# First block of a decoder-trunk kernel: four value tiles ahead of the key panels, and half of the first x unit on another DMA queue

## The chip, the cores and the metric

The kernel runs on all eight NeuronCores of one Trainium2 chip, with no exchange between them. The metric is the device time of the slowest core, in microseconds. A core has a matrix engine (TensorE, PE in the profile), a vector engine (VectorE, DVE), an activation engine (ScalarE, ACT), GpSimd (POOL) and a queue processor (SyncE, SP). Each engine runs its own list of instructions in order, and engines wait for one another by semaphores. PSUM, into which TensorE writes, has eight banks of 512 fp32 columns.

## The reference, cut to what matters

One layer over 2048 tokens of width 1024. Around the change only the input projection of the mLSTM mixer matters:

```python
h = rmsnorm(x, g_mix_pre)
proj = h @ w_in
k = silu(causal_depthwise_conv(proj[..., keys], conv_qk))   # 4 heads of 128
v = proj[..., values]                                         # 4 heads of 128
gates = proj[..., gates] + b_gate                             # 4 input and 4 forget gates
hm = mlstm_heads(q, k, v, gates[..., :4], log_sigmoid(gates[..., 4:]))
```

The rest (pooling mixer, output projection, cross-attention into 256 memory tokens, SwiGLU feed-forward, each with a residual) follows afterwards and is not touched.

## The kernel before

Each core owns 256 tokens, but needs the mLSTM state of all tokens ahead of them. So it computes keys, values and gates of a window of 2048 tokens that ends with its own, in four blocks of 512 tokens (`BLOCKS`), each of four token tiles (`BT`). Products are taken as three matmuls of split operands: every fp32 unit is rounded by ScalarE to a high part (`hi`), and VectorE makes the low part (`lo`) by subtraction. `three` and `value_step` issue high x high, high x low and low x high.

**Units and their stream.** Everything that is loaded comes as units of about 512 KB (128 partitions x 1024 numbers) in the order of the list `STREAM`. SyncE issues them into a ring of four staging buffers (`raw`, `RAW = 4`): unit n may be issued once unit n - 4 has been split by VectorE and, for x, squared by ScalarE. `advance(to)` on ScalarE makes the high parts (and the squares of an x unit), `advance(to)` on VectorE the low parts (and adds the squares up). The first two units are fetched and split in halves (`first_units`). Before, the stream begins w_v 0, x 0, w_k 0, w_v 1, x 1, w_k 1 and so on: unit `w_k` j holds rows 2j and 2j+1 of all four key panels, gathered from four places of the tensor. Behind these twelve units come x 4 to x 15.

**The first block on TensorE.** `first_panels` walks over four pairs of k-steps. For each it does two value tiles (24 matmuls of 264 and 256 columns) and then three of the four key panels (18 matmuls of 512 columns). The two value tiles hold banks 2 to 5 (`v_bank`), the three key panels banks 0, 1 and 6 (`k_bank`), and the sums of squares bank 7 (`ss_bank`). Then `spread_rs(0)` turns the 512 factors of the norm into rows, and value tiles 2 and 3 and key panel 3 follow.

**What follows a tile or a panel.** `guess` (ScalarE) and `newton` (VectorE) make 1/rms out of the sums of squares. `keep_values` (ScalarE) takes a value tile out of PSUM and signals `v_out`. `spread_out` (ScalarE) copies the spread factors and signals `rs_out`. `key_panel` (VectorE) multiplies a key panel by them, which frees its bank (`k_out`), and convolves it (`conv_done`); `silu_panel` (ScalarE) then applies SiLU. `log_gates` (VectorE) prepares the gates and in its middle waits for `softplus` from `soft_gates` (ScalarE). `weigh`, `decay_weights`, `turn_gates`, `turn_columns` make the decay weights of a block. `keys(b, h)` on TensorE waits until panel n - 2 has been taken out (`k_out` of n - 1), as panels share two banks. `values(b, i)` waits until x unit 4b + 3 has been split.

The order of all this is written out by hand in each engine's list.

Of the kernel before, what the change touches and what calls it, by code (L numbers as in the profile page):

```python
# [13 lines left out]
ACT = mybir.ActivationFunctionType  # L14
# [5 lines left out]
P = 128  # L20
SEQ = 2048
D = 1024
KT = D // P
# [49 lines left out]
for kk in range(4):  # L73
    STREAM += [("w_v", kk), ("x", kk), ("w_k", kk)]
STREAM += [("x", j) for j in range(4, 16)] + [("mem", 0), ("mem", 1)]
# [7 lines left out]
def width(n):  # L83
    return 2 * VW if STREAM[n][0] == "w_v" else UNIT
# [48 lines left out]
def program(nc, t):  # L133
    with ExitStack() as es:
# [153 lines left out]
        WQ_BANK = M0, M1, 2, 3  # L288
        v_bank = lambda n: VB + 2 * (n % 2)
        k_bank = lambda n: M0 if n == 2 else KB + n % 2  # L290
        ss_bank = lambda n: (M1, KB, M0, M0, M0)[n]

        def parts(n):

            name, j = STREAM[n]
            data = raw[:, n % RAW, 0:width(n)]
            if name == "w_k":
                at = slice(2 * j * P, 2 * (j + 1) * P)
                return data.rearrange("p (h n) -> p h n", h=HEADS), [w_slots[:, :, low, at] for low in range(2)]
            return data, [slot(slot_of(n), low)[:, 0:width(n)] for low in range(2)]  # L300
# [11 lines left out]
        @block.sync  # L312
        def _(sp):

            for n in range(2):
                name, j = STREAM[n]
                sp.dma_start(raw[:, n, 0:width(n) // 2], t[name][j][:, 0:width(n) // 2]).then_inc(ld_first[n], 16)
            for n in range(2):
                name, j = STREAM[n]
                sp.dma_start(raw[:, n, width(n) // 2:width(n)], t[name][j][:, width(n) // 2:]).then_inc(ld[n], 16)  # L320
            for n in range(2, len(STREAM)):
                name, j = STREAM[n]
                if n >= RAW:

                    sp.wait_ge(*split_done(n - RAW))
                    if STREAM[n - RAW] in SQUARED:
                        sp.wait_ge(squared, SQUARED.index(STREAM[n - RAW]) + 1)
                at = slice(2 * j * P, 2 * (j + 1) * P)
                source = t[name][:, :, at].rearrange("h p n -> p h n") if name == "w_k" else t[name][j]
                sp.dma_start(parts(n)[0], source).then_inc(ld[n % RAW], 16)  # L330
# [78 lines left out]
        def _(pe):  # L409
# [33 lines left out]
            def first_panels():  # L443

                for kk in range(4):
                    for k in (2 * kk, 2 * kk + 1):
                        pe.wait_ge(first_lo, 2) if k == 0 else ready(AT["x", kk])
                        for i in range(2):
                            ins = value_step(0, i, k)
                            if k == KT - 1:  # L450
                                ins.then_inc(v_done, 1)
                    ready(AT["w_k", kk])
                    if kk == 3:
                        sum_squares(0)
                    for k in (2 * kk, 2 * kk + 1):
                        for h in range(3):
                            ins = three(ps[:, k_bank(h)], panel_w(K_SLOT + h, k),
                                        [xcols(0, k, low, 0, BLK) for low in range(2)], k == 0, k == KT - 1)
                            if k == KT - 1:
                                ins.then_inc(k_done, 1)  # L460

            def keys(b, h):

                n = HEADS * b + h
                pe.wait_ge(k_out, n - 1)
                if b and h < 2:

                    pe.wait_ge(kn_ready, BT * b - 1 + h)
                for k in range(KT):
                    if b and h == HEADS - 1 and k == KT // 2:  # L470
                        sum_squares(b + 1)
                    ins = three(ps[:, k_bank(n)], panel_w(K_SLOT + h, k),
                                [xcols(b, k, low, 0, BLK) for low in range(2)], k == 0, k == KT - 1)
                ins.then_inc(k_done, 1)
# [31 lines left out]
            def sum_squares(n):  # L506

                pe.wait_ge(summed, n + 1)
                if n > 1:

                    pe.wait_ge(arg_ready, n)
                for i in range(BT if n < BLOCKS else 2):
                    ins = nc.tensor.matmul(ps[:, ss_bank(n), i:i + 1], square_space[:, 0, i * P:(i + 1) * P], ones[:],  # L513
                                           start=True, stop=True)
                ins.then_inc(ss_done, 1)

            def spread_rs(n):

                pe.wait_ge(rs_ready, n + 1)
                if n:  # L520

                    pe.wait_ge(arg_ready, n)
                for i in range(BT if n < BLOCKS else 2):
                    col = rs[:, BT * n + i:BT * n + i + 1] if n < BLOCKS else m_rs[:, i:i + 1]
                    ins = nc.tensor.matmul(ps[:, M1, i * P:(i + 1) * P], col.to_broadcast([P, P]), ident[:],  # L525
                                           start=True, stop=True)
                ins.then_inc(rs_spread, 1)

            def turn_gates(b):
# [4 lines left out]
                if b:  # L534
                    pe.wait_ge(state_ready, b)
                else:
                    pe.wait_ge(k_out, 3)
                for i in range(BT):
# [23 lines left out]

            pe.wait_ge(consts, 7)
            first_panels()
            spread_rs(0)
            values(0, 2)
            values(0, 3)
            keys(0, 3)
            for b in range(1, BLOCKS):
                values(b, 0)  # L570
                if b > 1:
                    spread_rs(b)
                    turn_columns(b - 1)
                values(b, 1)
                if b == 1:
                    turn_gates(0)
                values(b, 2)
                if b == 1:
# [321 lines left out]
        def _(act):  # L900
# [38 lines left out]
            def guess(n):  # L939
                act.wait_ge(ss_done, n + 1)  # L940
                m = BT if n < BLOCKS else 2
                rsqrt_start(nc, own, rs_y0[:, 0:m], ps[:, ss_bank(n), 0:m], 1.0 / D, EPS).then_inc(rs_guess, 1)

# [36 lines left out]
            def first_tap(p):  # L980
# [4 lines left out]
                                     scale=taps[:, p, 0:1]).then_inc(tap_ready, 1)  # L985

            act.dma_start(columns[:], t["columns"]).then_inc(ld_small, 16)
            act.preload_act_table_set(LOG_EXP)
            act.wait_ge(ld_small, 16)
            first_units()  # L990
            square(1)
            advance(12)
            guess(0)
            keep_values(0, 0)
            spread_out(0)
            keep_values(0, 1)
            advance(13)
            act.preload_act_table(ACT.Silu)
            silu_panel(0)
            advance(14)  # L1000
            keep_values(0, 2)
            advance(15)
            silu_panel(1)
            advance(16)
            keep_values(0, 3)
            act.preload_act_table_set(LOG_EXP)
            advance(17)
            guess(1)

# [10 lines left out]

            soft_gates(0)
            keep_values(1, 0)
            act.preload_act_table(ACT.Silu)
            silu_panel(2)
            silu_panel(3)
            act.preload_act_table_set(LOG_EXP)
            keep_values(1, 1)
            advance(18)
            decay_weights(0)
            keep_values(1, 2)  # L1030
# [206 lines left out]
        def _(dve):  # L1237
# [49 lines left out]
            def newton(n):  # L1287
                dve.wait_ge(rs_guess, n + 1)
                m = BT if n < BLOCKS else 2
                to = rs[:, BT * n:BT * n + m] if n < BLOCKS else m_rs[:]  # L1290
                rsqrt_end(nc, own, to, rs_y0[:, 0:m], ps[:, ss_bank(n), 0:m], rs_tmp[:, 0:m], 1.0 / D, EPS).then_inc(rs_ready, 1)

# [99 lines left out]

            first_units()
            advance(12)
            newton(0)
            dve.wait_ge(consts, 7)
            key_panel(0, 0)
            advance(13)
            key_panel(0, 1)
            advance(16)  # L1400
            key_panel(0, 2)
            newton(1)
            log_gates(0)
            key_panel(0, 3)
            advance(17)
            weigh(0)
            for b in range(1, BLOCKS):
# [396 lines left out]
```

## Time and profile before

| what | value |
|---|---|
| median of 3 runs | 606.78 us (604.51 to 607.44) |
| the profiled execution, its own time | 606.65 us |
| its longest core span (core 2, the one the page shows) | 604.8 us |
| spans of the eight cores | 600.3 to 604.8 us |
| TensorE busy | 586.3 us, 97% of the span |
| VectorE busy | 422.6 us, 70% |
| ScalarE busy | 297.4 us, 49% |
| the chain that ended last | 90% TensorE, 6% VectorE, 2% DMA |

A span runs from the first to the last instruction of a core. The timeline lists instructions with start, duration, and in brackets how long the engine had been idle and what ended that. Matmuls overlap: the distance from one start to the next is what one costs, not the duration shown.

### The profile page before, as it was taken

The page shows a single profiled execution, that of the slowest core. Times are in us where ns is not written, and L with a number is a line of the kernel's source. Part 1 is how long each engine was busy: PE and PEld are TensorE (multiplying, and loading weights), DVE is VectorE, ACT ScalarE, POOL GpSimd, SP SyncE. Part 2 cuts the span into 40 slices and gives each one's busy share as a digit, 9 for nine tenths or more (in the row PEclk, how much of TensorE's full clock was granted, in tenths as well). Part 3 has the DMA queues.
Part 4 walks back from the last instruction along what each step waited for, and adds up shares of the span by engine and source line. Part 5 has one row for each costly group of instructions (what it writes and reads, how often), then busy time and mean ns, then how long its engine had stood idle before and what let it go on. Part 6 is the DMA issues. An engine that isn't in the chain of part 4 may idle for free.

```text
span 604.8 us, 9882 instructions; the slowest of 8 cores (600.3 to 604.8 us)
## 1 busy us (share of the span) xinstructions
PE 586.3 (97%) x3924; PEld 536.6 (89%) x3924; DVE 422.6 (70%) x711; ACT 297.4 (49%) x502; POOL 8.1 (1%) x24
## 2 busy tenths in 40 slices
PE   3999999999999999999999999999999999999995
PEld 3899998899899888979889988878999999999994
DVE  2839967926763599988799786778666556665665
ACT  4729552355253344447465564557444444434343
POOL 1000000000000001000000000000000000000000
PEclk9999999999999999999999999999999999999999
DMA  7732120012012103529646634623666565556411
GB/s 206 229 126 89 55 103 36 2 56 83 1 36 70 36 35 122 173 77 280 235 164 215 215 127 155 190 90 135 212 212 198 184 190 194 175 186 197 175 70 69
DMA packets 24588, 81.71 MB, mean 135 GB/s; under 512 B 2720, under 2 KB 4768, under 8 KB 24544
## 3 DMA queue, kind: packets, MB, share of 16 engines
q1 hardware_dynamic: 23136, 76.59, 38.6%
q0 software_dynamic: 1264, 4.46, 2.3%
q8 instruction: 31, 0.51, 0.3%
q14 instruction: 13, 0.11, 0.1%
q10 hardware_dynamic: 144, 0.05, 0.0%
HBM read 80.04 MB, written 1.05 MB: 134 GB/s over the span
## 4 chain that ended last, share of the span: by engine, by line
PE 90%; DVE 6%; DMA 2%; ACT 1%; issue 1%; SPq 0%; DVEq 0%; ACTq 0%
PE ps L416 23%; PE ps L418 22%; PE ps L417 22%; PE ps L427 8%; PE ps L428 7%; PE ps L502 2%; DMA raw<-in_w_k 2%; DVE conv L1376 1%; PE ps L488 1%; PE ps L525 1%; DVE v_slots L1252 1%; DVE w_slots L1252 1%; PE ps L848 1%; PE ps L513 1%; PE ps L729 1%
## 5 line engine op out<-in xcount | busy, mean ns | idle before, releaser
L1252 DVE TENSOR_TENSOR w_slots<-raw,w_slots 128x1024 fp32r<-128x1024 f32 x58 | 69.5, 1221 | 25.7 <-ACT w_slots L915 25.5
L1252 DVE TENSOR_TENSOR v_slots<-raw,v_slots 128x1024 fp32r<-128x1024 f32 (+1 forms) x59 | 70.7, 1223 | 23.6 <-ACT v_slots L915 23.4
L915 ACT ACTIVATE w_slots<-raw 128x1024 fp32r<-128x1024 f32 x58 | 59.2, 1047 | 6.0 <-DMA raw<-in_wq 3.0
L416 PE MATMUL ps<-turned,w_slots 128*128 128x256 f32 x216 | 61.2, 283 | 0.9 <-DVE turned L1631 0.9
L915 ACT ACTIVATE v_slots<-raw 128x1024 fp32r<-128x1024 f32 (+1 forms) x59 | 60.2, 1051 | 2.6 <-DMA raw<-in_w_v 1.4
L418 PE MATMUL ps<-turned,w_slots 128*128 128x256 f32 x216 | 61.1, 283 | 0.0
L417 PE MATMUL ps<-turned,w_slots 128*128 128x256 f32 x216 | 61.1, 283 | 0.0
L417 PE MATMUL ps<-turned,v_slots 128*128 128x256 f32 x200 | 56.0, 280 | 0.0
L418 PE MATMUL ps<-turned,v_slots 128*128 128x256 f32 x200 | 56.0, 280 | 0.0
L416 PE MATMUL ps<-turned,v_slots 128*128 128x256 f32 x200 | 55.9, 280 | 0.0
L427 PE MATMUL ps<-v_slots,late_slots 128*128 128x264 f32 x192 | 47.0, 287 | 0.0
L428 PE MATMUL ps<-v_slots,late_slots 128*128 128x256 f32 x192 | 46.5, 281 | 0.0
L416 PEld LDWEIGHTS ps<-turned,w_slots 128*128 128x128 f32 x216 | 41.4, 192 | 1.6 <-issue 1.1
L417 PEld LDWEIGHTS ps<-turned,w_slots 128*128 128x128 f32 x216 | 41.4, 192 | 0.4
L418 PEld LDWEIGHTS ps<-turned,w_slots 128*128 128x128 f32 x216 | 41.4, 192 | 0.0
L417 PEld LDWEIGHTS ps<-turned,v_slots 128*128 128x128 f32 x200 | 37.6, 188 | 0.4
L416 PEld LDWEIGHTS ps<-turned,v_slots 128*128 128x128 f32 x200 | 37.6, 188 | 0.4
L418 PEld LDWEIGHTS ps<-turned,v_slots 128*128 128x128 f32 x200 | 37.9, 190 | 0.0
L1376 DVE SCALAR_TENSOR_TENSOR conv<-u,columns,conv 128x512 f32<-128x512 f32 x48 | 36.1, 752 | 1.7
L427 PEld LDWEIGHTS ps<-v_slots,late_slots 128*128 128x128 f32 x192 | 36.2, 188 | 0.3 <-issue 0.3
L428 PEld LDWEIGHTS ps<-v_slots,late_slots 128*128 128x128 f32 x192 | 36.2, 188 | 0.0
L416 PE MATMUL ps<-late_slots,w_slots 128*128 128x512 f32 (+1 forms) x96 | 35.4, 369 | 0.0
(326 smaller groups left out, 1535.4 us busy)
## 6 DMA issues: line engine op xcount, KB each, us to landing
raw<-in_w_gate SPq DMA_DIRECT2D x22, 512.0 KB, 3.2
raw<-in_w_up SPq DMA_DIRECT2D x22, 512.0 KB, 4.5
raw<-in_w_down SPq DMA_DIRECT2D x22, 512.0 KB, 4.0
raw<-in_x SPq DMA_DIRECT2D x15, 512.0 KB, 3.9
raw<-in_wk SPq DMA_DIRECT2D x8, 512.0 KB, 3.6
raw<-in_w_out SPq DMA_DIRECT2D x8, 512.0 KB, 5.5
raw<-in_wq SPq DMA_DIRECT2D x8, 512.0 KB, 4.2
raw<-in_wv SPq DMA_DIRECT2D x8, 512.0 KB, 4.2
```

Of the source, the lines that this page charges most:

```text
L416: nc.tensor.matmul(out, w[0], x[0], start=start, stop=False)
L417: nc.tensor.matmul(out, w[0], x[1], start=False, stop=False)
L418: return nc.tensor.matmul(out, w[1], x[0], start=False, stop=stop)
L427: nc.tensor.matmul(ps[:, bank, 0:VA], x[xl], w[wl][:, 0:VA], start=begin, stop=end)
L428: ins = nc.tensor.matmul(ps[:, bank + 1, 0:VW - VA], x[xl], w[wl][:, VA:VW], start=begin, stop=end)
L488: ins = nc.tensor.transpose(ps[:, bank, h * P:(h + 1) * P], k_t[:, h, i * P:(i + 1) * P], ident[:])
L502: ins = nc.tensor.matmul(out, kn[:, i % 2, h], vn[:, v_slot(n), h], start=i == 0 and h % 2 == 0, stop=i == tiles - 1 and h % 2 == 1)
L513: ins = nc.tensor.matmul(ps[:, ss_bank(n), i:i + 1], square_space[:, 0, i * P:(i + 1) * P], ones[:], start=True, stop=True)
L525: ins = nc.tensor.matmul(ps[:, M1, i * P:(i + 1) * P], col.to_broadcast([P, P]), ident[:], start=True, stop=True)
L915: ins = nc.scalar.activation(hi, data, ACT.Copy)
L1252: ins = nc.vector.tensor_tensor(lo, data, hi.bitcast(F32), ALU.subtract)
L1376: ins = nc.vector.scalar_tensor_tensor(to, tap(c), taps[:, panel, c:c + 1], to, ALU.mult, ALU.add)
```

## The change

- The stream puts all of w_v 0 to 3 and x 0 to 3 first, and then the four key panels as whole, contiguous units (`w_k` j is now head j's panel).
- `first_values` replaces `first_panels`: at each k-step all four value tiles, in all eight banks. The sums of squares go into the last four columns of bank 1, without a start flag. Then `keys(0, 0)` to `keys(0, 3)`, with two banks; the first two wait for value tile 0 to be taken out, the third and fourth for key panels 0 and 1. `spread_rs(0)` sits in the middle of `keys(0, 0)`.
- The first half of x 0 is fetched by ScalarE's queue, ahead of `columns`; SyncE issues only the first half of w_v 0 and then the second halves.
- ScalarE and VectorE get a new order for the first block: the gates come before the first key panel, `turn_gates(0)` before `values(1, 1)`.

```diff
 for kk in range(4):
-    STREAM += [("w_v", kk), ("x", kk), ("w_k", kk)]
+    STREAM += [("w_v", kk), ("x", kk)]
+STREAM += [("w_k", j) for j in range(4)]
...
-        v_bank = lambda n: VB + 2 * (n % 2)
-        k_bank = lambda n: M0 if n == 2 else KB + n % 2
-        ss_bank = lambda n: (M1, KB, M0, M0, M0)[n]
+        v_bank = lambda n: (KB, M0, VB, VB + 2)[n] if n < BT else VB + 2 * (n % 2)
+        k_bank = lambda n: KB + n % 2
+        ss_bank = lambda n: (KB + 1, KB, M0, M0, M0)[n]
...
-            for n in range(2):
-                name, j = STREAM[n]
-                sp.dma_start(raw[:, n, 0:width(n) // 2], t[name][j][:, 0:width(n) // 2]).then_inc(ld_first[n], 16)
+            sp.dma_start(raw[:, 0, 0:VW], t["w_v"][0][:, 0:VW]).then_inc(ld_first[0], 16)
...
+            def first_values():
+
+                for k in range(KT - 2):
+                    pe.wait_ge(first_lo, 2) if k == 0 else ready(AT["x", k // 2])
+                    for i in range(BT):
+                        value_step(0, i, k)
+                ready(AT["x", 3])
+                for i in range(BT):
+                    value_step(0, i, KT - 2)
+                    if i == 0:
                         sum_squares(0)
+                    value_step(0, i, KT - 1).then_inc(v_done, 1)
...
             def keys(b, h):
 
                 n = HEADS * b + h
-                pe.wait_ge(k_out, n - 1)
+                if n < 2:
+
+                    pe.wait_ge(v_out, 1)
+                else:
+                    pe.wait_ge(k_out, n - 1)
+                if b == 0:
+                    ready(AT["w_k", h])
...
+                    if n == 0 and k == KT // 2:
+                        spread_rs(0)
...
             pe.wait_ge(consts, 7)
-            first_panels()
-            spread_rs(0)
-            values(0, 2)
-            values(0, 3)
-            keys(0, 3)
+            first_values()
+            for h in range(HEADS):
+                keys(0, h)
...
+            act.dma_start(raw[:, 1, 0:BLK], t["x"][0][:, 0:BLK]).then_inc(ld_first[1], 16)
             act.dma_start(columns[:], t["columns"]).then_inc(ld_small, 16)
             act.preload_act_table_set(LOG_EXP)
             act.wait_ge(ld_small, 16)
             first_units()
             square(1)
-            advance(12)
+            advance(10)
             guess(0)
             keep_values(0, 0)
+            advance(11)
+            keep_values(0, 1)
+            advance(12)
+            keep_values(0, 2)
+            keep_values(0, 3)
             spread_out(0)
-            keep_values(0, 1)
-            advance(13)
-            act.preload_act_table(ACT.Silu)
-            silu_panel(0)
             advance(14)
-            keep_values(0, 2)
-            advance(15)
-            silu_panel(1)
-            advance(16)
-            keep_values(0, 3)
-            act.preload_act_table_set(LOG_EXP)
-            advance(17)
-            guess(1)
...
             soft_gates(0)
+            act.preload_act_table(ACT.Silu)
+            silu_panel(0)
+            advance(15)
+            silu_panel(1)
+            advance(16)
+            act.preload_act_table_set(LOG_EXP)
+            advance(17)
+            guess(1)
             keep_values(1, 0)
...
             first_units()
+            advance(10)
+            newton(0)
             advance(12)
-            newton(0)
             dve.wait_ge(consts, 7)
+            log_gates(0)
+            advance(14)
             key_panel(0, 0)
-            advance(13)
+            advance(15)
             key_panel(0, 1)
             advance(16)
             key_panel(0, 2)
+            key_panel(0, 3)
             newton(1)
-            log_gates(0)
-            key_panel(0, 3)
+            weigh(0)
             advance(17)
-            weigh(0)
```

In the new stream units 0 to 7 are w_v and x in turn, 8 to 11 the key panels, and 12 to 16 are x 4 to x 8, so `advance(14)` covers x 4 and x 5, `advance(15)` x 6, `advance(16)` x 7.

## Rows read from the trace of the kernel before

**Rows 1.** Waits of TensorE, core 2: total us, times, longest us

```profile
PE ps L427 <- DVE x_slots L1284: 7.9, 2, 6.9
PE ps L416 <- DVE w_slots L1252: 1.9, 1, 1.9
```

**Rows 2.** Spans of two cores, of the list of all eight

```profile
core 2: 604.8 us, clock 0.998
...
core 6: 602.3 us, clock 0.999
```

**Rows 3.** Timeline of TensorE, core 2: start us, duration us

```profile
6.94 0.56 PE L427 MATMUL ps<-v_slots,x_slots 128*128 128x264 f32 x1 [6.94 <-DVE x_slots L1284]
...
15.66 0.79 PE L416 MATMUL ps<-x_slots,w_slots 128*128 128x512 f32 x1 [1.89 <-DVE w_slots L1252]
...
18.81 0.55 PE L417 MATMUL ps<-x_slots,w_slots 128*128 128x512 f32 x1
...
21.51 0.28 PE L427 MATMUL ps<-v_slots,x_slots 128*128 128x264 f32 x1
...
24.40 0.39 PE L416 MATMUL ps<-x_slots,w_slots 128*128 128x512 f32 x1
...
28.52 0.28 PE L427 MATMUL ps<-v_slots,spare_slots 128*128 128x264 f32 x1
...
43.38 1.05 PE L525 MATMUL ps<-ident,rs 128*128 128x128 f32 x8
```

**Rows 4.** Timeline of TensorE, core 6, first stretch

```profile
9.18 0.56 PE L427 MATMUL ps<-v_slots,x_slots 128*128 128x264 f32 x1 [9.18 <-DVE x_slots L1284]
...
14.45 0.39 PE L416 MATMUL ps<-x_slots,w_slots 128*128 128x512 f32 x1
```

**Rows 5.** Timeline of ScalarE, core 6, first halves of the first two units

```profile
5.30 0.64 ACT L936 ACTIVATE v_slots<-raw 128x520 fp32r<-128x520 f32 x1 [2.84 <-DMA columns<-in_columns]
7.52 0.72 ACT L936 ACTIVATE x_slots<-raw,columns 128x512 fp32r<-128x512 f32 x1 [1.59 <-DMA raw<-in_x]
```

**Rows 6.** Timeline of ScalarE, core 2

```profile
14.57 1.07 ACT L915 ACTIVATE v_slots<-raw 128x1040 fp32r<-128x1040 f32 x1 [0.22 <-DMA raw<-in_w_v]
...
39.35 0.17 ACT L112 ACTIVATE rs_y<-ps 128x4 f32<-128x4 f32 x1 [7.25 <-PE ps L513]
...
41.57 0.27 ACT L968 ACTIVATE gates<-ps,rs 128x8 f32<-128x8 f32 x1
44.47 0.60 ACT L949 ACTIVATE rs_rows<-ps 128x512 f32<-128x512 f32 x1 [2.62 <-PE ps L525]
...
49.43 0.63 ACT L976 ACTIVATE k_t<-conv 128x512 f32<-128x512 f32 x1
49.97 1.32 ACT L913 ACTIVATE late_slots<-raw,columns 128x512 fp32r<-128x512 f32 x2
...
52.15 0.81 ACT L962 ACTIVATE vn<-ps,rs 128x256 f32<-128x256 f32 x2
...
68.24 0.21 ACT L1012 ACTIVATE mag<-mag 128x16 f32<-128x16 f32 x1 [1.65 <-DVE mag L1322]
```

**Rows 7.** Timeline of VectorE, core 2

```profile
49.22 1.41 DVE L1248 SCALAR_TENSOR_TENSOR late_slots<-raw,columns,late_slots 128x512 fp32r<-128x512 f32 x2
50.55 0.16 DVE L1386 COPY u<-tails 128x3 f32<-128x3 f32 x1
50.74 0.69 DVE L1387 TENSOR_TENSOR u<-ps,rs_rows 128x512 f32<-128x512 f32 x1
...
54.56 1.42 DVE L1248 SCALAR_TENSOR_TENSOR late_slots<-raw,columns,late_slots 128x512 fp32r<-128x512 f32 x2
...
57.15 1.42 DVE L1248 SCALAR_TENSOR_TENSOR late_slots<-raw,columns,late_slots 128x512 fp32r<-128x512 f32 x2
...
68.81 0.18 DVE L1326 SCALAR_TENSOR_TENSOR soft<-gates,mag 128x16 f32<-128x16 f32 x1 [0.30 <-ACT mag L1013]
...
69.11 0.16 DVE L1386 COPY u<-tails 128x3 f32<-128x3 f32 x1
```

More of the change, by code:

```diff
@@ L288, in program @@
         WQ_BANK = M0, M1, 2, 3
-        v_bank = lambda n: VB + 2 * (n % 2)
-        k_bank = lambda n: M0 if n == 2 else KB + n % 2
-        ss_bank = lambda n: (M1, KB, M0, M0, M0)[n]
+        v_bank = lambda n: (KB, M0, VB, VB + 2)[n] if n < BT else VB + 2 * (n % 2)
+        k_bank = lambda n: KB + n % 2
+        ss_bank = lambda n: (KB + 1, KB, M0, M0, M0)[n]
+        ss_at = lambda n: BANK - BT if n == 0 else 0
         def parts(n):
@@ L296, in parts @@
             data = raw[:, n % RAW, 0:width(n)]
-            if name == "w_k":
-                at = slice(2 * j * P, 2 * (j + 1) * P)
-                return data.rearrange("p (h n) -> p h n", h=HEADS), [w_slots[:, :, low, at] for low in range(2)]
             return data, [slot(slot_of(n), low)[:, 0:width(n)] for low in range(2)]
@@ L327, in _ @@
                         sp.wait_ge(squared, SQUARED.index(STREAM[n - RAW]) + 1)
-                at = slice(2 * j * P, 2 * (j + 1) * P)
-                source = t[name][:, :, at].rearrange("h p n -> p h n") if name == "w_k" else t[name][j]
-                sp.dma_start(parts(n)[0], source).then_inc(ld[n % RAW], 16)
+                sp.dma_start(parts(n)[0], t[name][j]).then_inc(ld[n % RAW], 16)
             for n in range(2 * TT):
@@ L441, in panel_w @@
                 return [slot(s, low)[:, k * P:(k + 1) * P] for low in range(2)]
[L443 to L453, printed above, removed]
-                        sum_squares(0)
[L455 to L460, printed above, removed]
+            def first_values():
[7 more added lines that the diff above has]
+                    if i == 0:
+                        sum_squares(0)
+                    value_step(0, i, KT - 1).then_inc(v_done, 1)
             def keys(b, h):
                 n = HEADS * b + h
-                pe.wait_ge(k_out, n - 1)
+                if n < 2:
[4 more added lines that the diff above has]
+                    ready(AT["w_k", h])
                 if b and h < 2:
@@ L508, in sum_squares @@
                 pe.wait_ge(summed, n + 1)
+                if n == 1:
+                    pe.wait_ge(k_out, 3)
                 if n > 1:
@@ L512, in sum_squares @@
                 for i in range(BT if n < BLOCKS else 2):
-                    ins = nc.tensor.matmul(ps[:, ss_bank(n), i:i + 1], square_space[:, 0, i * P:(i + 1) * P], ones[:],
-                                           start=True, stop=True)
+                    at = ss_at(n) + i
+                    ins = nc.tensor.matmul(ps[:, ss_bank(n), at:at + 1], square_space[:, 0, i * P:(i + 1) * P], ones[:],
+                                           start=n > 0, stop=n > 0)
                 ins.then_inc(ss_done, 1)
@@ L522, in spread_rs @@
                     pe.wait_ge(arg_ready, n)
+                else:
+                    pe.wait_ge(v_out, 2)
                 for i in range(BT if n < BLOCKS else 2):
@@ L535, in turn_gates @@
                     pe.wait_ge(state_ready, b)
-                else:
-                    pe.wait_ge(k_out, 3)
                 for i in range(BT):
@@ L573, in _ @@
                     turn_columns(b - 1)
-                values(b, 1)
                 if b == 1:
                     turn_gates(0)
+                values(b, 1)
                 values(b, 2)
@@ L940, in guess @@
                 act.wait_ge(ss_done, n + 1)
+                if n == 0:
+                    act.wait_ge(v_done, 1)
                 m = BT if n < BLOCKS else 2
-                rsqrt_start(nc, own, rs_y0[:, 0:m], ps[:, ss_bank(n), 0:m], 1.0 / D, EPS).then_inc(rs_guess, 1)
+                ss = ps[:, ss_bank(n), ss_at(n):ss_at(n) + m]
+                rsqrt_start(nc, own, rs_y0[:, 0:m], ss, 1.0 / D, EPS).then_inc(rs_guess, 1)
             def spread_out(n):
@@ L1027, in _ @@
             keep_values(1, 1)
+            decay_weights(0)
             advance(18)
-            decay_weights(0)
             keep_values(1, 2)
@@ L1290, in newton @@
                 to = rs[:, BT * n:BT * n + m] if n < BLOCKS else m_rs[:]
-                rsqrt_end(nc, own, to, rs_y0[:, 0:m], ps[:, ss_bank(n), 0:m], rs_tmp[:, 0:m], 1.0 / D, EPS).then_inc(rs_ready, 1)
+                ss = ps[:, ss_bank(n), ss_at(n):ss_at(n) + m]
+                rsqrt_end(nc, own, to, rs_y0[:, 0:m], ss, rs_tmp[:, 0:m], 1.0 / D, EPS).then_inc(rs_ready, 1)
             def weigh_keys(b, i):
```

## The prediction

> **What bounds the kernel now.** I began with the waits of TensorE. In core 2 they come to 7.9 us for the first x unit, 1.9 us for the first piece of w_k [rows 1], and, after those, nothing in the whole of the projection stage. So TensorE sets the end: what it loses at the start, or anywhere later, goes into the span one for one, and what ScalarE and VectorE do counts only where TensorE waits for it. The list of cores was next. Core 2 is 2.5 us longer than core 6 [rows 2], and the timelines of TensorE say why. Core 6 starts late, at 9.18, and then never stops; core 2 starts at 6.94, but has done its 24 value matmuls by about 13.7 and then waits until 15.66 [rows 3, 4]. The granted clock of both stretches is printed as full, yet the distance between matmuls shows the lower of the two levels (1.2 of 2.4 GHz) at first: 24 value matmuls take 5.27 us in core 6 (9.18 to 14.45), and 2.89 us once it is fast (21.51 to 24.40). In core 2, with its two pauses, the slow distance lasts until 18.81.
>
> Prices of TensorE at full clock: a value matmul 2.89/24 = 0.120 us; a panel matmul (28.52 - 24.40)/18 = 0.229 us, so a whole panel of 24 is 5.5 us; a spread or a sum of squares 0.8 us [rows 3].
>
> **The matmuls themselves.** 192 value matmuls, 96 panel matmuls, a spread and a sum of squares stand in the first block before and after: 0. Missing start flags and other banks change no count: 0 as well. `w_k` as whole panels is a simpler transfer of the same bytes; no row prices the difference, and TensorE needs these units only after the values, so I take 0 (a gain in landing would be hidden, a loss too).
>
> **The start.** x's first half now goes out first on ScalarE's queue, and `columns` behind it. In core 6 `columns` had landed at 5.30 and x's half at 7.52 [rows 5]; the work of ScalarE waits for both. I assume that `columns`, one issue (about 0.4 us) later, lands at 5.7, and x by then: high part of w_v 0.64, of x 0.72, low part about as long, TensorE at 7.95 instead of 9.18. Gain 1.2 us. The bounds: 0, if the bytes come no sooner, and 2.1 us, if core 6 then starts where core 2 does now (6.94). For core 2, which starts early already, I take 0.
>
> The Trainium skill (DMA: Bandwidth & Descriptors, "Issuing engines are not separate DMA queues") says that transfers issued by different engines run on the same 16 DMA engines and interleave, so that a second issuing engine saves only issue time. By that rule core 6 would gain about 0.4 us, not 1.2.
>
> **Pauses and clock at the start.** A k-step now gives 24 value matmuls instead of 12, so the second half of the first units is wanted 5.3 us after the start instead of 2.6, and w_k not at all. Core 2 loses its two waits after the first, 1.0 + 1.9 = 2.9 us [rows 1]. Its slow stretch costs now 24 x (0.220 - 0.120) = 2.4 us in value matmuls and 3.15 - 7 x 0.229 = 1.5 us in panel matmuls [rows 3, 4]; with no pause I take core 6's 2.4 us, a gain of 1.5. Against it stands a new wait: x 1 is the fourth unit, as w_v 1 was, whose high part began at 14.57 in core 2; with 1.33 each for high and low part it is split at 17.3 [rows 6, 7]. TensorE wants it after 48 value matmuls, 6.94 + 5.3 + 2.9 = 15.1. Wait 2.2 us (0 in a core where the data comes as in core 6). x 2 and x 3 are wanted 5.8 us apart, two units each, against three units per 7 us now, and I see no wait.
>
> **The turn from values to panels: a new wait.** Call V the moment at which TensorE has issued the last value matmul. From here `keys(0, h)` has only two banks: panel 2 waits for `k_out` of panel 0, panel 3 for that of panel 1. Panel 0 itself waits for value tile 0: from the end of its sums of squares to `v_out` before took 39.35 to 41.84, 2.5 us [rows 6], and 36 value matmuls (4.3 us) of the other tiles cover it. Before, three panels had banks of their own, and the fourth came two value tiles (11.6 us) later.
>
> What must happen until `k_out` of panel 0 is a chain through both engines, as I read their new orders:
> - `spread_rs(0)` stands behind 12 panel matmuls: V + 2.7. To ScalarE 1.1 (43.38 to 44.47), the copy 0.6 [rows 3, 6]: V + 4.4.
> - ScalarE then does `advance(14)`, x 4 and x 5, before `soft_gates`: 2 x 2.18 (49.97 to 52.15) [rows 6]: V + 8.8. Their data has landed by then.
> - `soft_gates` to VectorE 0.57 (68.24 to 68.81), on which `log_gates` has been standing idle since about V + 3, and 0.3 for its rest [rows 6, 7]: V + 9.7.
> - VectorE's own `advance(14)`: 1.33 for x 4 (49.22 to 50.55) and 2.59 for x 5 with its addition (54.56 to 57.15): V + 13.6. Then 0.88 of `key_panel(0, 0)` (50.55 to 51.43) [rows 7]: `k_out` at V + 14.5.
>
> TensorE has done panels 0 and 1 and the spread at V + 11.8. First stall: 2.7 us.
>
> - `key_panel` whole is 4.0 (50.55 to 54.56) [rows 7]: V + 17.6. ScalarE does `silu_panel(0)` before `advance(15)`, so only then come 0.6 of SiLU and 1.3 of x 6's high part [rows 6]; VectorE needs that for its own `advance(15)`, and stands idle until V + 19.5. 2.6 for x 6, 0.9 of the next panel: `k_out` of panel 1 at V + 23.0. TensorE was ready at 14.5 + 5.5 = V + 20.0. Second stall: 3.0 us.
> - The same once more: panel done V + 26.1, SiLU and x 7's high part V + 28.0, its low part V + 29.4. `values(1, 0)` wants x 7 at 23.0 + 5.5 = V + 28.5. Third stall: 0.9 us.
>
> Together 6.6 us; or in one subtraction: the chain is 29.4 long, TensorE's work beside it 4 x 5.5 + 0.8 = 22.8. Behind it I find no further wait: `k_out` of panel 2 is there about 0.2 us before the sum of squares in `values(1, 0)` wants the bank, and the gates are done earlier than before. No work of TensorE is left over to make up for a stall, as it hardly waits later. The bounds of this term: 0 if the chain ran beside the values, and 8 if every hand-over costs 0.1 more and the third wait grows with it.
>
> **Sum.** Core 6: 602.3 - 1.2 + 6.6 = 607.7. Core 2: 604.8 - 2.9 - 1.5 + 2.2 + 6.6 = 609.2 [rows 2]. The slowest core decides: 609.2. The profiled execution took 606.65 us for a span of 604.8, 1.85 more, and lies 0.1 below the median of the runs: **611.0 us**. That is 0.7% slower; 0.5% (3 us) is about what a measurement of this kernel can tell from no change.
>
> **The rivals.**
> 1. *The chain does not bind; only the start counts.* It would have to be 22.8 us or shorter instead of 29.4. For it speaks that the start is where the profile shows its waits. Against it, 8.3 us of the chain are the x 4 and x 5 steps of two engines one behind the other, by their order. Then core 2 gives 602.6 and core 6 601.1: 604.4 us, faster by 0.4%, or 602.5 if x 1 is in time and the start gains all it can. Chance 0.13, most of it for faster than 603.7 only if both come together.
> 2. *The chain binds, but shorter, or the start gains more.* With x 1 in time the slowest core is at 607.7, 609.5 us in all; with the third stall and half of the second gone, too, 607.2. Within 0.5%, both. Chance 0.27.
> 3. *The clock falls in a stall.* Two stalls are about 3 us, longer than any pause that the rows show in fast running. If it falls at the first, panel 2 takes up to 2.4 us more and ends at V + 22.4, still before V + 23.0: nothing. At the second, panel 3 ends 1.5 to 2.4 later than V + 28.5, and x 7 was late by 0.9 anyway: 0.6 to 1.5 us more, so 612 us. Chance 0.2. The Trainium skill (TensorE: Matmul & The Clock Gate, "HAM oscillation — how this bites in real kernels") describes this falling back to half rate in pauses between bursts of matmuls; no row here shows it, as no pause after 18.81 is as long.
> 4. *The second queue brings nothing* and the slow cores start as now: core 6 goes to 608.9, still below core 2. 611 stays.
>
> The forecast with its own range of 609.8 to 611.8 has 0.4 (rival 4 within it).
>
> **How the numbers follow.** Slower by over 0.5% (above 609.8): forecast and rival 3, 0.6. Within: rival 2 and most of rival 1, 0.3. Faster: 0.1. The range leaves out the lower part of rival 1 and the far end of rival 3: 606.5 to 612.7.
>
> **What would show it.** First wait of TensorE 1 us shorter in most cores, but not in the one like core 2. No pause after 12 matmuls. A wait of up to 2 us for x_slots in a core with late data. Then three waits of TensorE: in keys(0, 2) and keys(0, 3) for VectorE's u (the `k_out` product), about 2.7 and 3.0 us, and 0.9 us in values(1, 0) for the low part of x 7. VectorE idle for some 5 us behind ScalarE's logarithm in `log_gates`, and twice for 2 us ahead of x 6 and x 7. I am wrong if TensorE runs through the panels, or if one of these waits is longer because a transfer is late.

## The result, and the profile after

The changed kernel is slower: 1.0139 times the kernel before (95% interval 1.0075 to 1.0202), and 1.0118 (1.0097 to 1.0139) when both were timed again. The profiled execution took 615.71 us, the others that count 612.8 to 614.2. I had said 611.0 with a range to 612.7: the sign was right, the size too small. (In some executions of several versions, the kernel before among them, a die runs at a lower granted clock and takes longer; all comparisons of time here leave those out.)

The waits of TensorE on core 2, which has the longest span again (613.9 us), answer to [rows 1]; columns are total us, times, longest:

```profile
PE ps L422 <- DVE x_slots L1290: 11.0, 1, 11.0
PE ps L411 <- DVE u L1394: 3.6, 2, 2.4
PE ps L411 <- DVE v_slots L1254: 2.0, 1, 2.0
...
PE ps L422 <- DVE late_slots L1254: 0.8, 1, 0.8
```

The first row is the start, 4.0 us later than before on this core. The second is panels 2 and 3, the last x 7. The third I had not foreseen; it is a late unit of w_out, the weights of an output projection, in the middle of the kernel, and only this core has it.

TensorE's timeline on the same core, beside [rows 3]:

```profile
10.98 0.56 PE L422 MATMUL ps<-v_slots,x_slots 128*128 128x264 f32 x1 [10.98 <-DVE x_slots L1290]
...
37.06 0.40 PE L411 MATMUL ps<-x_slots,w_slots 128*128 128x512 f32 x1
...
51.46 0.50 PE L411 MATMUL ps<-x_slots,w_slots 128*128 128x512 f32 x1 [2.40 <-DVE u L1394]
...
60.02 0.50 PE L411 MATMUL ps<-x_slots,w_slots 128*128 128x512 f32 x1 [1.22 <-DVE u L1394]
...
66.61 0.36 PE L422 MATMUL ps<-v_slots,late_slots 128*128 128x264 f32 x1 [0.85 <-DVE late_slots L1254]
...
298.19 0.50 PE L411 MATMUL ps<-v_slots,turned 128*128 128x512 f32 x1 [1.99 <-DVE v_slots L1254]
```

Panel 0 begins at 37.06, which is V, the moment at which the value matmuls have been issued. The next three rows are then V + 14.4, V + 23.0 and V + 29.55, where the prediction had 14.5, 23.0 and 29.4. From 10.98 to 37.06 there is no pause: the waits in the middle of the values are gone. But the wait ahead of panel 3 is 1.22 us, not 3.0. The stretches say why (after the times: length, then busy time and count for PE, PEld, DVE, ACT and POOL, then the granted clock, DMA share, GB/s):

```profile
51.40:52.96 1.56, 1.50 (x7) 1.23 (x7) 1.42 (x5) 0.00 (x0) 0.00 (x0) 1.00 0.77 315
52.96:56.33 3.37, 3.37 (x9) 2.61 (x8) 1.50 (x2) 1.80 (x4) 0.00 (x0) 0.50 0.04 16
56.33:60.00 3.67, 2.48 (x11) 1.73 (x9) 3.41 (x5) 1.01 (x2) 0.00 (x0) 0.99 0.23 76
```

After the first pause of 2.4 us the granted clock goes to 0.50, the level of 1.2 GHz, for 3.4 us. Panel 2 takes 1.8 us longer, and TensorE is that much less early for panel 3. Four of the eight cores look like this. In the other four the clock falls after the second pause instead: their two waits are 2.4 and 2.8 us, panel 3 is the slow one, and no wait for x 7 is left; from V to the first matmul that uses x 7 they need 30.1 to 30.2 us instead of 29.55. This is core 0:

```profile
PE ps L411 <- DVE u L1394: 5.2, 2, 2.8
```

The start, ScalarE's timeline on core 2, beside [rows 5] (of core 6):

```profile
8.80 0.64 ACT L936 ACTIVATE v_slots<-raw 128x520 fp32r<-128x520 f32 x1 [5.85 <-DMA columns<-in_columns]
9.34 0.71 ACT L936 ACTIVATE x_slots<-raw,columns 128x512 fp32r<-128x512 f32 x1
```

`columns`, 48 KB, lands at 8.8 instead of 5.3 or less. Of the DMA issues, the two from ScalarE's queue took, from issue to landing (last column, us), first in core 2, then in core 6:

```profile
raw<-in_x ACTq DMA_DIRECT2D x1, 256.0 KB, 6.7
...
columns<-in_columns ACTq DMA_DIRECT2D x1, 48.0 KB, 7.6
```

```profile
raw<-in_x ACTq DMA_DIRECT2D x1, 256.0 KB, 4.7
...
columns<-in_columns ACTq DMA_DIRECT2D x1, 48.0 KB, 6.1
```

The first is issued at 0.74 us, the second at 1.18. So in core 6 x's half landed at 5.4, 2.1 us earlier than before, and `columns` at 7.3, 2.0 us later. Over the eight cores x's half took 4.2 to 6.7 us and landed at 5.9 in the mean, where it was 6.8 before; `columns` took 5.5 to 7.6, where it was 3.1 to 4.5. The late one is `columns`, and ScalarE waits for it alone; only in core 2 was x's half itself later than before, too (7.4 against 5.3).

Over all eight cores the first matmul comes at 8.8 to 11.0 us, 9.9 in the mean; before it was 6.9 to 9.2, mean 8.5. The mean of the spans went from 602.2 to 610.0.

The chain itself, ScalarE's and VectorE's part in core 2, beside [rows 6, 7]. First ScalarE:

```profile
40.91 0.60 ACT L953 ACTIVATE rs_rows<-ps 128x512 f32<-128x512 f32 x1 [0.88 <-PE ps L529]
41.40 1.32 ACT L913 ACTIVATE late_slots<-raw,columns 128x512 fp32r<-128x512 f32 x2
...
45.76 0.20 ACT L1010 ACTIVATE mag<-mag 128x16 f32<-128x16 f32 x1
...
54.53 0.63 ACT L980 ACTIVATE k_t<-conv 128x512 f32<-128x512 f32 x1 [7.03 <-DVE conv L1383]
55.07 1.32 ACT L913 ACTIVATE late_slots<-raw,columns 128x512 fp32r<-128x512 f32 x2
```

and VectorE:

```profile
46.31 0.18 DVE L1333 SCALAR_TENSOR_TENSOR soft<-gates,mag 128x16 f32<-128x16 f32 x1 [5.48 <-ACT mag L1011]
...
50.72 0.69 DVE L1394 TENSOR_TENSOR u<-ps,rs_rows 128x512 f32<-128x512 f32 x1
...
56.49 1.42 DVE L1254 SCALAR_TENSOR_TENSOR late_slots<-raw,columns,late_slots 128x512 fp32r<-128x512 f32 x2 [1.99 <-ACT late_slots L913]
...
65.05 1.42 DVE L1254 SCALAR_TENSOR_TENSOR late_slots<-raw,columns,late_slots 128x512 fp32r<-128x512 f32 x2 [1.99 <-ACT late_slots L913]
```

VectorE is idle for 5.5 us behind ScalarE's work on x 4 and x 5, and twice for 2.0 us behind a SiLU that stands ahead of the next x. Between the first bracket and the product at 50.72 it splits x 4 and x 5 itself. These stretches, in which one engine's own order keeps the bank from being given back, are what makes the chain longer than TensorE's work.

### The profile page after: what moved, and what is told of

Read it like the earlier page. It is cut to its first block, busy times and chain, and to the rows that moved or that the text cites. A ratio compares the mean times of both kernels' runs of the same rounds, so it can differ in the third digit from the quotient of the medians.

```text
span 613.9 us, 9884 instructions; the slowest of 8 cores (607.8 to 613.9 us)
## 1 busy us (share of the span) xinstructions
PE 587.7 (96%) x3924; PEld 537.0 (87%) x3924; DVE 422.6 (69%) x711; ACT 297.0 (48%) x502; POOL 8.1 (1%) x24
## 4 chain that ended last, share of the span: by engine, by line
PE 83%; DVE 10%; DMA 3%; ACT 2%; issue 1%; DVEq 0%; ACTq 0%
PE ps L411 20%; PE ps L413 20%; PE ps L412 20%; PE ps L422 8%; PE ps L423 8%; PE ps L499 2%; DVE conv L1383 2%; DMA raw<-in_w_out 2%; DMA columns<-in_columns 1%; PE ps L485 1%; DVE late_slots L1254 1%; ACT late_slots L913 1%; DVE w_slots L1258 1%; PE ps L529 1%; DVE v_slots L1258 1%
## 5 line engine op out<-in xcount | busy, mean ns | idle before, releaser
L980 ACT ACTIVATE k_t<-conv 128x512 f32<-128x512 f32 x16 | 10.0, 632 | 58.9 <-DVE conv L1383 58.9
```

The lines of the kernel that those rows point to most:

```text
L980: nc.scalar.activation(k_t[:, h], conv[:, n % 2], ACT.Silu).then_inc(silu_done, 1)
```

## The experiments

Two local causes were claimed (theory A): the late start, and the chain through ScalarE and VectorE that gives the banks back. Each was taken away alone, then both; then each was taken apart. Ratios are to the kernel before, timed on the same chip.

### The changed kernel again

> The changed kernel itself, unedited, timed again beside the kernel before, as a base for the others. Theory A (two local causes: TensorE starts later because columns lands behind x's half on ScalarE's queue, 8.8 to 11.0 us against 6.9 to 9.2, and the chain from the spread to x 7 of 29.4 us against 22.8 us of TensorE's work): first waits of 9 to 11 us, then waits of 2.4, 1.2 to 2.8 and 0 to 0.9 us in panels 2, 3 and the first value tile of block 1, ratio 1.010 to 1.016. Rival B (a transfer of w_out that was late by 2 us on the slowest core made much of the loss): ratio near 1.008 where that wait is not there.

No edit. 1.0118 (1.0097 to 1.0139), executions of 612.8 to 614.2 us. No core's first 100 us differ in kind from the first profile. That is theory A's figure, not the 1.008 of rival B. No core of this second profile has the long w_out wait; it (2 us and the clock behind it) makes the 615.71 of the first profile, not the loss.

### The start put back

> The changed kernel, but both first halves are issued by SyncE's queue as before, and ScalarE's queue has only columns. Theory A: columns lands at 3.9 to 5.3 us again, TensorE starts at 7 to 9 us on every core, 1.4 us earlier in the mean over the cores, and the time falls by 1.4 to 2 us; the three later waits stay as they are. Rival B (the order of the stream, not the queue, makes the first units late): the start stays at 9 to 11 us and the time does not move.

```diff
             sp.dma_start(raw[:, 0, 0:VW], t["w_v"][0][:, 0:VW]).then_inc(ld_first[0], 16)
+            sp.dma_start(raw[:, 1, 0:BLK], t["x"][0][:, 0:BLK]).then_inc(ld_first[1], 16)
...
-            act.dma_start(raw[:, 1, 0:BLK], t["x"][0][:, 0:BLK]).then_inc(ld_first[1], 16)
             act.dma_start(columns[:], t["columns"]).then_inc(ld_small, 16)
```

Only one execution counts, 611.09 us (1.7 us or more below the changed kernel's); its spans have a mean of 607.8 against 610.0. TensorE starts at 7.0 to 9.0, mean 7.8. The later waits are unchanged, here core 0:

```profile
PE ps L423 <- DVE x_slots L1290: 7.6, 1, 7.6
PE ps L412 <- DVE u L1394: 3.6, 2, 2.4
PE ps L423 <- DVE late_slots L1254: 0.9, 1, 0.9
```

By these two profiles the queue part of the change costs 2.1 us of start, as against the same stream without it. The stream's order is not what makes the start late.

### The chain made shorter

> The changed kernel with another order on two engines only: ScalarE does soft_gates right after the spread copy and then the high parts of x 4 to x 7 before any SiLU; VectorE does key_panel(0, 0) before it splits x 4 and x 5. Theory A: k_out of panel 0 comes at about V + 7.3 (V: last value matmul issued) instead of 14.5, of panel 1 at V + 15, x 7 is split at V + 22, so all three waits of TensorE (4.5 to 6.1 us) and the half-clock stretches go, and the time falls by 6 to 7 us; the late start stays. Rival B (the two banks are what stops TensorE, whatever the order): the waits in panels 2 and 3 stay above 2 us each and the time falls by less than 2 us.

```diff
             spread_out(0)
-            advance(14)
...
             soft_gates(0)
+            advance(16)
             act.preload_act_table(ACT.Silu)
             silu_panel(0)
-            advance(15)
             silu_panel(1)
-            advance(16)
```

on ScalarE, and on VectorE

```diff
             log_gates(0)
-            advance(14)
             key_panel(0, 0)
-            advance(15)
+            advance(14)
             key_panel(0, 1)
             advance(16)
```

1.0006 (0.9990 to 1.0021), executions of 606 to 607: 6.5 to 7 us faster than the changed kernel. In the first 100 us TensorE has one wait left in every core, its start (core 3, the longest):

```profile
PE ps L422 <- DVE x_slots L1288: 11.6, 1, 11.6
```

The same two banks, the same work, another order: the chain was the cost, not the banks. The clock stays up, too, at 1.00 in this part of all eight cores. From V to the first matmul that uses x 7 it is 22.7 us in every core, against 29.55 to 30.2 in the changed kernel and 22.8 in the prediction for TensorE's work alone. So the 6.6 us of the prediction are 6.8 to 7.5, the clock's share of up to 0.6 in them.

### Both edits

> Both edits together: first halves on SyncE's queue as before, and the new order. Theory A, with the two costs adding up: about 8 us faster than the changed kernel, and 1 to 3 us faster than the kernel before, since the pauses after the first 12 matmuls are gone too: ratio to before 0.994 to 0.999. Rival B (either edit only moves the wait elsewhere): no faster than the better of the two alone, and not faster than before.

> First halves on SyncE's queue and the short chain, unedited, timed again beside the others of this call: 0.995 to 0.9985 of before.

0.9967 (0.9949 to 0.9985), and 0.9977 (0.9964 to 0.9989) the second time: faster than the kernel before by 0.2 to 0.3%, the best version found. TensorE starts at 6.3 to 9.7 in the first profile (mean 7.4) and at 6.5 to 7.7 in the second (mean 7.2), and waits once more at most, for x 1; core 0 of the second:

```profile
PE ps L423 <- DVE x_slots L1288: 7.0, 1, 7.0
PE ps L423 <- DVE x_slots L1252: 1.1, 1, 1.1
```

The two costs add up: about 2 us for the start, 6.8 for the chain, 9 for both. The rest of the change is worth something when neither stands in its way; how much of that is the four value tiles at once and how much the whole panels was not taken apart in this version.

### Only the first link of the chain

> The changed kernel with the first halves on SyncE's queue, and one step of ScalarE moved: soft_gates ahead of x 4 and x 5. Theory A: that takes 2.6 us out of the first link of the chain only: the wait in panel 2 falls from 2.4 to about 0.1 us, those in panel 3 (2.8) and of x 7 (0.9 or absorbed) stay, and the time falls by 2 to 2.6 us against the run with only the start put back, to about 1.003 of before. The clock then should fall once, in panel 3, if a pause of 2.8 us is what it falls for. Rival B: taking 2.6 us out of one link is given back at the next one, and the time stays near 1.007 of before.

```diff
             spread_out(0)
-            advance(14)
...
             soft_gates(0)
+            advance(14)
             act.preload_act_table(ACT.Silu)
```

(with the start put back). 1.0045 (1.0030 to 1.0060), 2.7 us below the start put back alone; the wait ahead of panel 2 is gone and the one ahead of panel 3 is 2.8 us in all eight cores. In four cores the clock falls after it or in it, in four not. Core 1, then core 2, a stretch in panel 3 of each:

```profile
55.80:59.19 3.39, 3.39 (x10) 2.63 (x8) 1.90 (x3) 1.39 (x3) 0.00 (x0) 0.51 0.03 13
```

```profile
53.90:57.90 4.00, 4.00 (x18) 3.31 (x19) 2.83 (x5) 0.99 (x2) 0.00 (x0) 1.00 0.28 111
```

Ten matmuls in 3.4 us against eighteen in 4.0. In core 4 the clock stays at 0.50 longer, over the whole of 54 to 60 us. A link is worth what it is long, 2.7 us for a forecast 2.6, and nothing is given back. A pause of 2.8 us is one after which the clock may fall, not one after which it must; what decides it, these runs do not show.

### The new start in the kernel before

> The kernel before, with only the fetch of the first halves changed: x's half on ScalarE's queue, columns behind it. Theory A: columns lands at 6.5 to 9.5 us, TensorE starts at 9 to 11 us instead of 7 to 9, and the time rises by 1 to 2 us (ratio 1.001 to 1.004). Rival C (the late start belongs to the new stream order): start and time as before.

```diff
-            for n in range(2):
-                name, j = STREAM[n]
-                sp.dma_start(raw[:, n, 0:width(n) // 2], t[name][j][:, 0:width(n) // 2]).then_inc(ld_first[n], 16)
+            sp.dma_start(raw[:, 0, 0:VW], t["w_v"][0][:, 0:VW]).then_inc(ld_first[0], 16)
...
+            act.dma_start(raw[:, 1, 0:BLK], t["x"][0][:, 0:BLK]).then_inc(ld_first[1], 16)
             act.dma_start(columns[:], t["columns"]).then_inc(ld_small, 16)
```

Start at 9.1 to 11.8, mean 10.2 against 8.5, `columns` at 6.9 to 9.6. In the first 100 us no core pauses any more after its first matmul, where two did before. The time is 1.0011 (0.9989 to 1.0033), which excludes neither that nothing is lost nor that all of the 1.7 us (0.28%) is. The mean of the eight spans is 0.9 us longer than in the profile before, so part of the start seems to come back; with one profile of each I count that as likely, not as shown.

### Columns first

> Short chain as in the run with the new order, x's first half still on ScalarE's queue, but columns ahead of it there. Theory A (columns was late because it stood behind x's half in one queue): columns lands at 4 to 5.5 us again, TensorE starts at 7 to 8.5 us, time within 0.3% of the version with both edits (0.997 of before). Rival C (two queues at once slow each other, whatever the order): the start stays above 9 us in the mean. The Trainium skill (DMA: Bandwidth & Descriptors, Issuing engines are not separate DMA queues) lets one expect no more from the second queue than the saved issue time, about 0.4 us.

```diff
-            act.dma_start(raw[:, 1, 0:BLK], t["x"][0][:, 0:BLK]).then_inc(ld_first[1], 16)
             act.dma_start(columns[:], t["columns"]).then_inc(ld_small, 16)
+            act.dma_start(raw[:, 1, 0:BLK], t["x"][0][:, 0:BLK]).then_inc(ld_first[1], 16)
```

This went against my simple reading. 1.0003 (0.9989 to 1.0018), not 0.997. `columns` is early again, but x's half is not; ScalarE on core 0:

```profile
4.71 0.64 ACT L936 ACTIVATE v_slots<-raw 128x520 fp32r<-128x520 f32 x1 [1.77 <-DMA columns<-in_columns]
8.04 0.72 ACT L936 ACTIVATE x_slots<-raw,columns 128x512 fp32r<-128x512 f32 x1 [2.70 <-DMA raw<-in_x]
```

On the eight cores it lands at 7.35 to 8.4 us, though it is issued at 1.18 us, exactly as in the kernel before, where it was there at 5.3 to 7.5. TensorE starts at 9.5 in the mean, above the 9 us that rival C asked for. From issue to landing `columns` took 3.2 to 4.2 us here and x's half 6.1 to 7.2. In the changed kernel it was the other way round: there x's half stood first and took 4.2 to 6.7, and `columns` 5.5 to 7.6. So it is not `columns` that is slow, but whatever stands second in ScalarE's queue. In second place of SyncE's queue, issued at the same moment with the same units beside it, x's half took 3.5 to 4.9 us in the second profile of the best version and 3.8 to 6.2 with only the start put back. So the order within ScalarE's queue is only half of it (rival C, in part).

### Nothing beside it

> columns, then x's half on ScalarE's queue, short chain, and SyncE's queue issues the first half of w_v 0 and then nothing until x's half has landed. Theory E (in the other queue x's half is not early, since it shares the DMA engines with the units that SyncE issues at the same time: landing at 7.4 to 8.4 us): with nothing beside it, it lands at 3.5 to 5 us, and TensorE starts at 6 to 7 us. Rival (ScalarE's queue is itself slow, by some 2 us): it still lands at 7 us or later.

```diff
             sp.dma_start(raw[:, 0, 0:VW], t["w_v"][0][:, 0:VW]).then_inc(ld_first[0], 16)
+            sp.wait_ge(ld_first[1], 16)
             for n in range(2):
```

(on top of the last one). Now x's half has landed when ScalarE comes to it, on core 0 at 4.61 or sooner, and by 4.6 to 6.5 us on all eight cores:

```profile
4.07 0.64 ACT L937 ACTIVATE v_slots<-raw 128x520 fp32r<-128x520 f32 x1 [1.13 <-DMA columns<-in_columns]
4.61 0.70 ACT L937 ACTIVATE x_slots<-raw,columns 128x512 fp32r<-128x512 f32 x1
```

TensorE starts at 7.0 in the mean (6.2 to 8.2), the earliest of all, and pays it back with waits of 1.1 to 2.4 us for x 1: 1.0014 (0.9993 to 1.0036). From issue to landing x's half takes 3.3 to 5.3 us instead of 6.1 to 7.2. So ScalarE's queue is not slow in itself: what makes its second transfer late is the 1.5 MB in four transfers that SyncE issues at the same time and nobody needs yet. That much of theory E is shown. Why the same transfer is earlier when it stands second in SyncE's own queue is not shown; that it runs ahead there of all that is issued behind it is the obvious reading, and the next experiment does not bear it out.

### The third unit held back

> The best version so far (first halves on SyncE's queue, short chain), but SyncE issues w_v 1 only when x's first half has landed. Theory E: x's half, 7.3 to 8.0 us on two cores, lands at 4 to 6 on all, the slowest core starts at about 7 instead of 9.7, and x 1 comes up to 2 us later, split at 15 to 17 us when it is wanted at 14 to 15: 0 to 1 us better than without the hold. Rival: the wait for x 1 takes back more than the start gives, and the time is that of before.

```diff
+            sp.wait_ge(ld_first[1], 16)
             for n in range(2, len(STREAM)):
                 name, j = STREAM[n]
                 if n >= RAW:
```

(on the best version). 0.9990 (0.9978 to 1.0001), and no gain at all: x's half lands at 6.4 to 7.0 on six cores, where it was there by 4.9 to 6.1 on all eight without the hold, and the start is 8.0 in the mean against 7.2, timed side by side. If x's half simply ran ahead of what stands behind it in its queue, the hold would have changed nothing. Nor is second place in SyncE's queue always early: in the first profile of the best version two cores had x's half at 7.3 and 8.0. Neither theory had this; why it is later I leave open.

### w_v 1 ahead of w_k 0, and w_k stored whole, both in the kernel before

> The kernel before with w_v 1 fetched ahead of w_k 0. One look at the start. Theory D (the gathered w_k 0, whose packets are 1 KB instead of 4, holds back the second transfer in flight): TensorE starts at 7 to 8 us in the mean over the cores, as in the run with the start put back, instead of 8.5. Rival: the start stays at 8.5, and only the pause after the first 24 matmuls grows, as w_k 0 is later.

> The kernel before, with w_k stored in memory as its units are read (the same bytes, contiguous per partition, packets of 4 KB instead of 1 KB); order, banks and queues as before. It tells what part of the gain of the best version so far (0.997 of before) is the contiguous panels and what the order of the work. Theory D (the gathered w_k 0 holds back x's first half): TensorE starts at 7 to 8 us in the mean, not 8.5, and the time falls by 0.5 to 1 us. Rival A (only the order counts): start 8.5, time within 0.1% of before.

The first edit, then the second:

```diff
-for kk in range(4):
+STREAM += [("w_v", 0), ("x", 0), ("w_v", 1), ("w_k", 0), ("x", 1), ("w_k", 1)]
+for kk in range(2, 4):
     STREAM += [("w_v", kk), ("x", kk), ("w_k", kk)]
```

```diff
-                at = slice(2 * j * P, 2 * (j + 1) * P)
-                source = t[name][:, :, at].rearrange("h p n -> p h n") if name == "w_k" else t[name][j]
+                source = t[name][j].rearrange("p (h n) -> p h n", h=HEADS) if name == "w_k" else t[name][j]
...
+    every["w_k"] = every["w_k"].reshape(HEADS, P, 4, 2 * P).transpose(2, 1, 0, 3).reshape(4, P, UNIT)
```

The first: start 8.2 in the mean, as before within what one profile can tell; 1.0015 (0.9992 to 1.0037). The second: start 7.5 in the mean, a full microsecond earlier than before, and yet 1.0004 (0.9986 to 1.0022). Five of the eight cores now pause soon after the start. Core 7 shows it, the pauses after 12 and after 24 matmuls:

```profile
6.51 0.56 PE L426 MATMUL ps<-v_slots,x_slots 128*128 128x264 f32 x1 [6.51 <-DVE x_slots L1283]
...
10.30 0.59 PE L426 MATMUL ps<-v_slots,x_slots 128*128 128x264 f32 x1 [0.85 <-DVE x_slots L1283]
...
14.43 0.79 PE L415 MATMUL ps<-x_slots,w_slots 128*128 128x512 f32 x1 [1.16 <-DVE w_slots L1251]
```

So an earlier start alone is worth nothing measurable in this kernel, most likely because TensorE's first work is too short to last until the next unit. That the gathered packets are what held x back fits the means (7.5 against 8.5), but a start varies by 2 us between the cores of one execution, and I count it as likely, not as shown.

## Why the prediction was right or wrong

- **The turn from values to panels: right.** 29.55 us measured for 29.4 predicted, each hand-over within 0.15 us of its forecast, and a shorter chain gives back 6.5 to 7 us for 6.6.
- **The rivals on the chain.** "The chain does not bind" is refuted. "The clock falls in a stall" had a fifth of the chance and happened in all eight cores, once each; its price was mostly absorbed, as its text said, because the chain and not TensorE sets the next hand-over: in core 2 panel 2's 1.8 us only shorten the wait for panel 3 from 3.0 to 1.2. Where panel 3 is the slow one it takes the place of the third wait and costs 0.6 us on top (30.1 to 30.2 instead of 29.55). The Trainium skill (TensorE: Matmul & The Clock Gate, "HAM oscillation — how this bites in real kernels") describes how the clock falls back to half rate in waits between bursts of matmuls. The trace agrees that it does, with 0.50 granted after pauses of 2.4 and 2.8 us; but the waits of the page's example are longer than these, and after a pause of 2.8 us four cores of one run here kept the full clock.
- **The start: this is the step that failed.** "I assume that `columns`, one issue (about 0.4 us) later, lands at 5.7, and x by then": x's half did, at 5.4 in core 6 and 5.9 in the mean, but `columns` landed at 7.3 in core 6 and at 6.7 to 8.8 over the cores. I had priced its new place behind 256 KB as one issue; it cost 2.0 us in core 6. For a gain of 1.2 us in core 6 the chip gave a loss of 0.3, for 0 in core 2 a loss of 4.0, and over the eight cores the start is 1.4 us later in the mean, 2.1 later than the same stream gives through SyncE's queue. My bounds were 0 and a gain; a loss I had excluded with no row for it. Rival 4 had the second queue bring nothing, which was still too kind. What the runs showed in place of the assumption: the second transfer in ScalarE's queue takes 5.5 to 7.6 us from issue to landing while SyncE's queue has its units in flight, and 3.3 to 5.3 when it has not. The Trainium skill (DMA: Bandwidth & Descriptors, "Issuing engines are not separate DMA queues") says that transfers of different engines run on the same 16 DMA engines and interleave, and that a second issuing engine saves only issue time. The trace agrees with the first part, as the one queue's transfers delay the other's; the saving of 0.4 us that I had worked out from the second part was a loss of 0.3 in core 6.
- **Pauses and clock at the start: right in part.** In core 2 the two waits after the first (2.9 us) are gone, and the slow stretch is 4.5 us long instead of 11.9 with its pauses. The 2.2 us for x 1 did not come, since TensorE itself was late; with an early start such a wait is seen, at 1.1 us in core 0 of the best version and up to 2.4 with the fetches held back.
- **`w_k` as whole panels, taken at 0:** likely 1 us of start, as the gathered units seem to hold back x's half, and hidden here by the late `columns`; that is argued, not shown.
- **The sum.** From core 2: 604.8 + 4.0 (start) - 2.9 (pauses) - 1.9 (shorter slow stretch) + 6.8 (chain, 29.55 against 22.8) = 610.8. The rest of the 613.9 is the late w_out of this core: 2.0 us of pause, and behind it 3.4 us at the half clock, by my estimate some 1.5 more; these two make 3.5 where 3.1 are missing:

```profile
298.10:299.00 0.90, 0.81 (x3) 0.72 (x4) 0.69 (x2) 0.20 (x1) 0.00 (x0) 0.86 0.65 264
299.00:300.00 1.00, 1.00 (x3) 0.75 (x3) 1.00 (x2) 0.09 (x1) 0.00 (x0) 0.50 0.62 168
```

Why that transfer was late in one core of this execution is open. The ratio of 1.0118 rests on other executions, of about 613 us.

## What to carry to other kernels

When an edit halves the number of banks that a producer has, write down the whole chain that gives a bank back, through every engine's own order and with what stands ahead of each hand-over, and compare its length with the producer's work: here that gave 29.4 us for a measured 29.55 before anything ran, and the repair was to move a few lines. When a transfer moves to another queue, price anew every transfer that it is put in front of, small ones too: here the large one came 0.9 us earlier in the mean and the 48 KB behind it 3.1 us later. Holding back what nobody needs yet is no sure repair: it made the start earlier in one version and later in another, and saved no time in either. And weigh a start together with what follows it: starting TensorE 1 us earlier was worth nothing measurable in the kernel before, most likely because the work that it started with did not last until the next unit.

## What the runs showed of the hardware that I had not expected

- A 256 KB transfer issued at 1.2 us as the second of ScalarE's queue landed at 7.35 to 8.4 us beside all that SyncE's queue issues at the start, and by 4.6 to 6.5 with only 260 KB of that beside it. A 48 KB transfer in the same place took 5.5 to 7.6 us, and alone in its queue 3.1 to 4.5.
- TensorE's granted clock fell to 0.50 for about 3.4 us after single pauses of 2.0, 2.4 and 2.8 us in otherwise dense work, in one core for 6 us or more, and stayed at 1.00 after a pause of 2.8 in four cores of one kernel. The half speed of the first microseconds is not in that column: it shows 1.00 there, while 24 value matmuls take 5.3 us in core 6 of the kernel before instead of 2.9.
